# A hybrid decoder trunk on eight cores: the last out chunks and the norm by row block, and a key tile inside a pair's turn

**Profiler page.** How to read it: one execution, slowest core, us unless ns; L and a number is a source line. 1 busy time by engine, 2 the same in 40 slices (tenths; PEclk the granted TensorE clock), 3 DMA queues, 4 the chain that set the end, 5 groups by cost and what they waited for, 6 DMA issues and landing times.

```text
span 754.4 us, 9134 instructions; the slowest of 8 cores (749.9 to 755.5 us)
## 1 busy us (share of the span) xinstructions
PE 667.7 (89%) x3236; PEld 530.5 (70%) x3236; DVE 464.5 (62%) x844; ACT 377.0 (50%) x668; POOL 361.0 (48%) x339
## 2 busy tenths in 40 slices
PE   3997999799979989998277898899899999999995
PEld 2754766576868878876165676688777888888884
DVE  5876688878999969999979776534411111111114
ACT  3132422234867998887363345744644344444441
POOL 3111111100014688888714333334467687888873
PEclk9886888778989999999589899999999999999999
DMA  8943356153001111111302000058745456555511
GB/s 242 338 126 111 113 152 183 56 162 118 0 1 56 57 56 56 57 56 24 88 0 84 1 1 1 15 185 265 221 142 177 156 186 190 182 188 187 191 48 56
DMA packets 22780, 85.44 MB, mean 113 GB/s; under 512 B 2640, under 2 KB 5072, under 8 KB 20048
## 3 DMA queue, kind: packets, MB, share of 16 engines
q1 hardware_dynamic: 22736, 84.88, 35.9%
HBM read 73.33 MB, written 9.44 MB: 110 GB/s over the span
## 4 chain that ended last, share of the span: by engine, by line
PE 56%; DVE 26%; ACT 8%; issue 5%; POOL 3%; DMA 1%; DVEq 0%; POOLq 0%; SPq 0%; ACTq 0%
PE bank L1625 19%; PE bank L1616 10%; PE bank L1618 10%; PE bank L1617 10%; DVE hits_long L1284 5%; PE bank L1591 4%; PE bank L1765 2%; DVE area_d L1328 2%; ACT hits_short L806 2%; DVE stats L1023 1%; PE bank L1712 1%; ACT area_b L919 1%; POOL rstd L512 1%; DVE scores L1258 1%; POOL area_l_parts L672 1%
## 5 line engine op out<-in xcount | busy, mean ns | idle before, releaser
L1625 PE MATMUL bank<-area_a,area_b 128*128 128x256 f32 x512 | 114.0, 383 | 0.0
L1625 PEld LDWEIGHTS bank<-area_a,area_b 128*128 128x128 f32 x512 | 98.4, 193 | 13.7
L672 POOL TENSOR_TENSOR area_l_parts<-area_b,area_l_parts 128x1024 fp32r<-128x1024 f32 x36 | 86.4, 2422 | 22.6 <-ACT area_l_parts L910 22.6
L672 POOL TENSOR_TENSOR area_l_parts<-area_c,area_l_parts 128x1024 fp32r<-128x1024 f32 x34 | 80.8, 2404 | 26.2 <-ACT area_l_parts L910 26.2
L1625 PE MATMUL bank<-area_d,area_a 128*128 128x320 f32 x256 | 89.2, 514 | 0.0
L1616 PE MATMUL bank<-area_l_parts,keys_parts 128*128 128x512 f32 x208 | 82.1, 395 | 1.8 <-POOL area_l_parts L672 1.4
L1618 PE MATMUL bank<-area_l_parts,keys_parts 128*128 128x512 f32 x208 | 81.1, 390 | 0.0
L1617 PE MATMUL bank<-area_l_parts,keys_parts 128*128 128x512 f32 x208 | 81.0, 389 | 0.0
L1625 PEld LDWEIGHTS bank<-area_d,area_a 128*128 128x128 f32 x256 | 57.4, 230 | 24.9 <-issue 2.2
L1284 DVE TENSOR_SCALAR_CACHE_REDUCE hits_long<-scores,cand_i 128x2048 f16<-128x2048 f32 x31 | 72.7, 2345 | 1.0
L1530 DVE SCALAR_TENSOR_TENSOR area_d<-area_d,bank 128x256 f32<-128x256 f32 x22 | 9.3, 421 | 101.1 <-ACT area_d L997 101.1
(11 more groups left out here) (316 smaller groups left out, 1467.1 us busy)
## 6 DMA issues: line engine op xcount, KB each, us to landing
area_b<-in_ffn_w_up SPq DMA_DIRECT2D x22, 512.0 KB, 4.0
area_c<-in_ffn_w_up SPq DMA_DIRECT2D x22, 512.0 KB, 3.9
area_b<-in_x_seq SPq DMA_DIRECT2D x16, 512.0 KB, 8.0
h_spill<-area_a SPq DMA_DIRECT2D x8, 1024.0 KB, 6.3
area_a<-h_spill SPq DMA_DIRECT2D x8, 1024.0 KB, 6.0
area_b<-in_ffn_w_down SPq DMA_DIRECT2D x12, 512.0 KB, 3.3
area_c<-in_ffn_w_down SPq DMA_DIRECT2D x10, 512.0 KB, 3.5
ring<-in_w_out SPq DMA_DIRECT2D x8, 512.0 KB, 5.2
```

Source lines behind the costliest of these rows:

```text
L672: pool.tensor_tensor(low, ring_of(m)[0], high.bitcast(f32), ALU.subtract).then_inc(split_low, 1)
L1625: return pe.matmul(dst, left, right, start=start, stop=stop)
```

**Timings so far.**

| | us |
|---|---|
| median of 2 runs | 764.83 |
| the two runs | 757.85, 771.81 |
| profiled execution, its own time | 757.65 |
| its span, slowest core (core 2) | 755.5 |
| spans of the 8 cores | 749.9 to 755.5 |
| busy, page's core: PE | 667.7 (89%) |
| busy: DVE / ACT / POOL | 464.5 / 377.0 / 361.0 |

**Task.**

```python
def reference(x, p, positions, ...):
    h = layer_norm(x, ln_emb_g, ln_emb_b)
    proj = h @ w_in                                   # 1024 -> 2120
    u_s5, x_rg, g_rg, q, k, v, qi, ki, wi = jnp.split(proj, pts, axis=-1)
    y_s5 = s5_mixer(u_s5, ...)                        # diagonal state space
    y_rg = rglru_mixer(x_rg, g_rg, ...)               # conv(4), gated recurrence
    y_at = dsa_mixer(q, k, v, qi, ki, wi, positions)  # rope, indexer, top 256 keys, attention
    mix = jnp.concatenate([y_s5, y_rg, y_at], axis=-1) @ w_out
    h = layer_norm(ALPHA * h + mix, ln1_g, ln1_b)
    g_ff, u_ff = jnp.split(h @ ffn_w_up, 2, axis=-1)  # 2 * 2816
    ffn = (jax.nn.silu(g_ff) * u_ff) @ ffn_w_down
    ple = jax.nn.sigmoid(h @ ple_w_gate) * (p @ ple_w_proj)
    return layer_norm(ALPHA * h + ffn + ple, ln2_g, ln2_b)
```

**Change tried.** Three orders change; no arithmetic, size or buffer does.

- Front: of the second x pair's four turns, parts 0 and 1 are issued first, then key tile 0, then parts 2 and 3, then key tile 1.
- Out product: chunks 6 and 7 run as a pair, first both for row block 0, then both for row block 1. Each row block has its own aggregate and its own inverse root on GpSimd, one column each instead of two at once, and VectorE waits for them one by one.
- h1 turns: turns 0 and 1 stand ahead of the last of the four p products, 2 and 3 behind it, and ScalarE's copies follow that order. The high split of the second up chunk stands ahead of the gate's tanh instead of behind it.

```diff
--- before.py
+++ after.py
@@ -677,12 +677,13 @@
             split_until(0, 1)
             spread(1)
             split_until(1, EARLY)
-            pool.wait_ge(aggr_done, GT + R)
-            norm(GT, slice(0, R))
+            for r in range(R):
+                pool.wait_ge(aggr_done, GT + r + 1)
+                norm(GT + r, slice(r, r + 1))
             split_until(EARLY, len(CUT))
             for r in range(R):
 
-                col, n = slice(r, r + 1), GT + 1 + r
+                col, n = slice(r, r + 1), GT + R + r
                 pool.wait_ge(square_done, r + 1)
                 pool.tensor_scalar(var_eps[:, col], row_square[:, col], 1.0 / D, EPS, ALU.mult, ALU.add).then_inc(rstd_done, 1)
                 pool.wait_ge(rstd_done, 2 * n + 1)
@@ -963,20 +964,28 @@
                            ).then_inc(p_high, 1)
 
 
-            split_until(EARLY + 2)
-            for n in range(4):
+            def pp_half(n):
                 half, r = divmod(n, 2)
-                if n == 3:
-                    split_until(EARLY + 3)
                 act.wait_ge(pp_ready, n + 1)
                 act.activation(half_pp[:, r, half * 512:(half + 1) * 512], bank[4 + r][:, :], ACT.Copy, scale=0.5
                                ).then_inc(pp_taken, 1)
-            for k in range(4):
+
+            def h1_turned(k):
                 normed_turn(("h1", k), h1T, 2 * k, 2)
                 act.wait_ge(*consumed(("h1", k)))
                 act.activation(h1_pair[0][:, 2 * k:2 * k + 2, :], h1T[:, 2 * k:2 * k + 2, :], ACT.Copy
                                ).then_inc(h1_high, 1)
-            split_until(CUT_AT["up", 0] + 1)
+
+            split_until(EARLY + 2)
+            for n in range(3):
+                pp_half(n)
+            split_until(EARLY + 3)
+            for k in (0, 1):
+                h1_turned(k)
+            pp_half(3)
+            for k in (2, 3):
+                h1_turned(k)
+            split_until(CUT_AT["up", 0] + 2)
             for n in range(4):
                 r, half = divmod(n, 2)
                 act.wait_ge(pg_ready, n + 1)
@@ -1501,11 +1510,10 @@
             for r in range(R):
                 dve.wait_ge(mixed_ready, 2 * r + 2)
                 tile_stats(r, [bank[2 * r][:, :], bank[2 * r + 1][:, :]])
-            for r in range(R):
                 tile_aggr(r, GT + r + 1)
-            dve.wait_ge(rstd_done, 2 * (GT + 1))
             for half in (0, 1):
                 for r in range(R):
+                    dve.wait_ge(rstd_done, 2 * (GT + r + 1))
                     dve.tensor_scalar(rows[:, r, half * 512:(half + 1) * 512], bank[2 * r + half][:, :], mv[:, r, 0:1],
                                       rstd[:, r:r + 1], ALU.subtract, ALU.mult).then_inc(normed, 1)
             low_halves(EARLY, EARLY + 2)
@@ -1560,7 +1568,7 @@
             def row_out(r):
 
                 dve.wait_ge(out_scaled, r + 1)
-                dve.wait_ge(rstd_done, 2 * (GT + 2 + r))
+                dve.wait_ge(rstd_done, 2 * (GT + R + 1 + r))
                 dve.wait_ge(square_done, r + 1)
                 for half in (0, 1):
                     cols = slice(half * 512, (half + 1) * 512)
@@ -1597,11 +1605,11 @@
                     turn(label + (k,), [x_tile[(first + r) % 4][:, c * P:(c + 1) * P]
                                         for c in (2 * k, 2 * k + 1) for r in (0, 1)])
 
-            def block_turn(b):
+            def block_turn(b, parts=range(4)):
 
                 first = R * (b + 1)
                 pe.wait_ge(normed, first + 2)
-                for k in range(4):
+                for k in parts:
                     if b >= 2:
                         pe.wait_ge(*h_consumed(b - 1, k))
                     elif k >= 2:
@@ -1670,11 +1678,15 @@
                 turn(("key", g), [k_dup[g % 2][:, P * h:P * (h + 1)] for h in range(3)])
 
             for b in range(NB):
-                if b + 1 < NB:
+                if b == 0:
+                    block_turn(1, (0, 1))
+                elif b + 1 < NB:
                     block_turn(b + 1)
                 for k in (2, 3):
                     pe.wait_ge(*h_consumed(b, k))
                 for g in (2 * b, 2 * b + 1):
+                    if g == 1:
+                        block_turn(1, (2, 3))
                     if g >= 2:
                         pe.wait_ge(rope_summed, 2 * R + g - 1)
                         pe.wait_ge(v_taken, g - 1)
@@ -1877,34 +1889,51 @@
             pe.wait_ge(glu_tanh, 2)
             residual(own_hT, (3, 2), True)
             pe.wait_ge(mix_low, 4)
-            for k in range(KT):
-                w = chunk(CUT_AT["out"] + k)
-                for n in range(4):
-                    r, half = divmod(n, 2)
-                    first, ins = product(bank[n][:, :], [t[:, k, r * P:(r + 1) * P] for t in mix_pair],
+            def out_part(k, r, w):
+
+                for half in (0, 1):
+                    first, ins = product(bank[2 * r + half][:, :], [t[:, k, r * P:(r + 1) * P] for t in mix_pair],
                                          [t[:, half * 512:(half + 1) * 512] for t in w], False, k == KT - 1)
-                    if n == 0:
+                    if r == (k == KT - 1) and half == 0:
                         begun(first)
                     if k == KT - 1:
                         ins.then_inc(mixed_ready, 1)
 
+            for k in range(KT - 2):
+                w = chunk(CUT_AT["out"] + k)
+                for r in range(R):
+                    out_part(k, r, w)
+            last_pair = [(k, chunk(CUT_AT["out"] + k)) for k in (KT - 2, KT - 1)]
+            for r in range(R):
+                for k, w in last_pair:
+                    out_part(k, r, w)
+
+            def p_product(half, r):
+                w = chunk(CUT_AT["ple_p"] + half)
+                if half:
+                    pe.wait_ge(pp_taken, r + 1)
+                for k in (0, 1):
+                    first, ins = product(bank[4 + r][:, :], [t[:, k, r * P:(r + 1) * P] for t in pT_pair],
+                                         [t[:, k * 512:(k + 1) * 512] for t in w], k == 0, k == 1)
+                    if r == 0 and k == 0:
+                        begun(first)
+                ins.then_inc(pp_ready, 1)
+
+            def h1_turn(k):
+                turn(("h1", k), [rows[:, r, c * P:(c + 1) * P] for c in (2 * k, 2 * k + 1) for r in (0, 1)])
+
             pe.wait_ge(*consumed(("p",)))
             pe.wait_ge(o_normed, R)
-            for half in (0, 1):
-                w = chunk(CUT_AT["ple_p"] + half)
-                for r in range(R):
-                    if half:
-                        pe.wait_ge(pp_taken, r + 1)
-                    for k in (0, 1):
-                        first, ins = product(bank[4 + r][:, :], [t[:, k, r * P:(r + 1) * P] for t in pT_pair],
-                                             [t[:, k * 512:(k + 1) * 512] for t in w], k == 0, k == 1)
-                        if r == 0 and k == 0:
-                            begun(first)
-                    ins.then_inc(pp_ready, 1)
-
-            for k in range(4):
-                pe.wait_ge(normed, GT + 2 + 2 * (k // 2))
-                turn(("h1", k), [rows[:, r, c * P:(c + 1) * P] for c in (2 * k, 2 * k + 1) for r in (0, 1)])
+            p_product(0, 0)
+            p_product(0, 1)
+            p_product(1, 0)
+            pe.wait_ge(normed, GT + 2)
+            h1_turn(0)
+            h1_turn(1)
+            p_product(1, 1)
+            pe.wait_ge(normed, GT + 4)
+            h1_turn(2)
+            h1_turn(3)
             for k in range(KT):
                 w = chunk(CUT_AT["ple_g"] + k)
                 if k % 2 == 0:
```

**After the run.** New time over old: 0.9918, so faster.

| | before | after |
|---|---|---|
| median, us | 765.63 (10 runs) | 769.18 (11 runs) |
| lowest to highest, us | 757.18 to 801.73 | 750.68 to 777.99 |
| ratio of undisturbed runs | | 0.9918, 95% interval 0.9895 to 0.9941 |
| spans of the cores in the profiled execution, us | 749.9 to 755.5 | 741.0 to 775.2 |

By the ratio the kernel became 0.8% faster, about 6 us, within 2% of the time before.

What follows compares the result with a forecast made beforehand. TensorE was taken to lead the chain of waits and stand idle in two stretches, the front and behind the out product. 5.5 + 0.7 + 1.2 = 7.4 us off 757.7 gave 750.3 us, range 745 to 758.

Steps and rivals of the forecast that it cites:

- the front: Second x pair's turns: key tile 0 fills TensorE's hole; up to 6 us off, 5.5 us taken.
- the two terms behind it: Behind the out product: 0.7 us for sooner rows and one ScalarE copy less, 1.2 us for the earlier split.
- the slow stretch: Right behind the front hole: TensorE's granted clock is 0.50 for 4 us, so key tiles 0 and 1 take 12.24 us.
- the 6 us: Front: upper bound of the gain, key turn 0 starting about 68.5 instead of 74.6 us; 5.5 us was taken.
- Turns of h1: Behind the out product: rows come 0.7 us sooner, ScalarE loses one 0.49 us copy ahead of turns 0 and 1; 0.7 us.
- Early split of the second up chunk: Ahead of the gate's tanh: takes ScalarE and GpSimd work (2.38 us) off the second up chunk's path; 1.2 us.
- The rival of the forecast: Key tiles and index products: denser front draws clock 0.7 instead of 0.8, time near 762 us; no separate chance given.

**Why the forecast time was wrong and the relative gain came out near it.**

**The time itself.** The forecast was 750.3 us with a range of 745 to 758; the median of 11 runs is 769.18 us. The step that failed is the base of the sum: it took 7.4 us off 757.7 us, the time of the one profiled execution, and put at nothing, without a reason, executions in which the cores of a die are granted a lower clock for long, although one of the two times known was 771.81 us. The runs showed such executions often: 6 of the 11 took 769.18 to 777.99 us, with granted clocks of 0.88 to 0.92 on the slowest cores against 0.92 to 0.96 on the others, and 5 of 10 runs of the kernel before took 771.81 to 801.73 us. The median of the two known times as a base would not have been enough either: 764.83 less 7.4 is 757.4 us. Four of the 11 runs took 750.68 to 753.09 us, close to the 750.3 of the sum. That the median of the whole change lies above that of the kernel before (765.63 us) comes from 6 of 11 runs against 5 of 10; whether the change makes such runs more frequent is not shown.

**The relative gain.** 1.0% was forecast and 0.8% measured (ratio 0.9918, interval 0.9895 to 0.9941). That it came out so near is partly luck: the front was counted too high (5.5 us, where 4.4 were left at the out product, and 3.1 with the front alone), and the two terms behind it too low (0.7 and 1.2 us, where 2.3 and 1.7 were measured).

**Main cause.** Work was put into holes in which TensorE had stood idle, and with the holes went the slow clock behind them, about 2.2 us in the front and 1.6 us behind the out product. Averaged over the cores that can be read, the first key is ready 5.7 us earlier, 4.4 us are left of that at the out product, the stretch to the first ple_g tanh loses another 2.3 us and the one from there to the first up product 1.7 us. That is 8.4 us as a mean over single cores, against about 6 us (4.5 to 8.0 by the interval) in the time of the slowest core. Part of the difference lies in which cores were profiled: the spans of the four average 744.0 us, against 752.3 for the 14 before, while all cores of the executions without such a clock loss average 746.6 us (40 cores) against 753.5 (80 cores), which is 6.9 us.

**Front: 5.5 us forecast.** Up to the first keys the steps came as forecast: on a core at the same clock key tile 0 ends in the hole, turn 3 starts without a wait, and key turn 0 waits for its rope until 68.96 us (68.5 forecast; the 74.6 us that the forecast set against it is core 0's, and its core 2 had 74.92). VectorE then keeps that lead: on core 0 its statistics of the pair of x tiles that it takes up at 124.33 us before start at 118.70 us after, 5.6 us earlier, because it leads the chain there. What was missed is what happens once TensorE leads again, which is shown on this core. Core 0 after, and then core 0 before, the turns and the two key tiles behind them:

```profile
142.97 2.74 PE L1618 MATMUL bank<-ident,area_b 128*128 128x128 f32 x16
145.50 5.36 PE L1633 MATMUL bank<-area_d,area_a 128*128 128x320 f32 x16
151.03 4.47 PE L1633 MATMUL bank<-area_d,area_a 128*128 128x320 f32 x16
```

```profile
148.60 1.91 PE L1610 MATMUL bank<-ident,area_b 128*128 128x128 f32 x16
150.35 4.47 PE L1625 MATMUL bank<-area_d,area_a 128*128 128x320 f32 x16
154.99 4.47 PE L1625 MATMUL bank<-area_d,area_a 128*128 128x320 f32 x16
```

A dip of the clock that fell into VectorE's time before now falls on the turns and a key tile, and 1.7 us go (2.74 + 5.36 against 1.91 + 4.47). With the front alone the mean lead was 5.5 us at the first key, 4.1 at the last and at the first scan of the search, and 3.1 at the out product; with the whole change it was 5.7, 3.7, 4.1 and 4.4. Part of this fall is the mix of cores: compared with cores of the same clock in the key stage, the whole change's lead was 5.2 us at the first key and 5.0 at the last at 1.00, and 6.5 and 6.3 at 0.81; with the front alone it was 5.1 and 4.1, and 6.8 and 6.6. So about 1 us or less is lost up to the last key. Cores of one kernel differ by 4 us and more between the search and attention, so the last of these numbers is not known to better than about 1 us, and what sets that spread stays open.

**Clock or work in the front.** Eight idle matmuls in the hole of the kernel before, of key tile 0's size, brought the first key forward by 2.2 us; moving the tile itself brought 5.5. So about 2.2 us are clock and the rest is work: 2.8 us on the cores at 1.00 and 4.6 us on those at 0.81, where filling the hole brought 2.3 and 2.2 us. The forecast had the slow stretch (granted clock 0.50 for 4 us) and counted it rightly as part of the 6 us. The Trainium skill, in "TensorE: Matmul & The Clock Gate", section "What's actually happening", says that "the default state is throttled, and activity releases the throttle". This case's trace agrees: the kernel before shows 0.50 behind a hole with 1.46 of 6.60 us busy, and with the hole filled key tiles 0 and 1 took 8.78 instead of 10.98 us on core 0, at a granted clock of 1.00 there on all six cores that are not at 0.81 in the key stage.

**Turns of h1: 0.7 us forecast, 2.3 measured.** The forecast counted rows that come 0.7 us sooner and one copy less in ScalarE's way. 0.65 us for the norm by row block and 0.15 us for the order of turns and products were measured, so the size is met, but by another way, which is luck. The rows came 0.9 us sooner, yet with the turns behind the p products TensorE's turns started no sooner (4.6, 6.5 and 8.0 us behind out's last statistics, 4.6, 6.5 and 8.1 before). VectorE's first low part of h1, which stood on the chain before with 1.84 us and which the forecast does not name, took 1.00 us. The copy did bring the last turns forward by 0.4 us (7.6 instead of 8.0), but that low part then took 1.57 us, and 0.15 us are left. The term was mis-sized because it left out the clock, which the same text had read and priced in the front. Behind the turns core 0 of the kernel before ran the ple_g matmuls between 526.5 and 529.1 us at 0.43 us each instead of 0.23, and the cores with that dip took 1.6 us longer for the stretch than the two cores without it (30.7 against 29.1 us). With the last p product between turns 1 and 2 no core showed the dip. The count: in three traces with the old tail (the kernel before again, the front alone, the idle matmuls in the front) 24 of 24 cores show the dip, in the first trace of the kernel before 6 of 8, and in another trace of the front alone, on another chip, 3 of the 4 that can be read. In the whole change, and in it with the split undone, 0 of 16 do, nor do the 2 that can be read in the whole change without its front. With the turns moved back 2 of 4 do; with nine idle matmuls in their hole, 0 of 2 that can be read, and the stretch takes 28.7 to 28.8 us instead of 30.0, though TensorE does 2 us more.

**Early split of the second up chunk: 1.2 us forecast, 1.7 measured.** Undoing this one line in the whole change brought the 1.7 us back on all eight cores (13.7 against 12.0 us), with ScalarE's 1.06 us and GpSimd's 2.38 us on the chain again. The forecast subtracted something for the next chunk being nearly as late; it was not late: GpSimd subtracts it straight behind the second (4.76 us for the two), and TensorE was busy for 12.00 of the 12.00 us between the first ple_g tanh and the first up product.

**The other side.** The rival of the forecast was that a denser front draws a lower clock over the key tiles. Core 0 was granted 0.91, 0.91, 0.91 and 0.83 in the four stretches of 20 us from 95 us on, against 0.83, 0.87, 0.96 and 0.98 before. The mean is 0.89 against 0.91, and the losses are single dips that fall elsewhere, not a lower level. The lead at the first scan was 4.1 us, so the rival fell. Four of the 8 cores of this execution ran the key stage at 0.81, but only 2 of 8 did with the front alone, 2 of 8 with the whole change but the early split, and 2 of 8 in each of the two traces before, so the runs do not tie that level to the denser front.

**What to carry to other kernels.**

A hole in TensorE's work costs its own length and often the stretch behind it at the lower clock (here 1.6 and 2.2 us): price both wherever a hole is closed, and close it with work that exists already. Before a gain of a front stage is carried to the end, look for the engine that leads each later stage: what stays whole while VectorE leads can be lost where TensorE leads again. Compare cores that were granted the same clock in the stage in question: a mean over two kinds of core showed 3.7 us at the last key where either kind by itself showed 5.0 or more. A forecast of a time, not of a ratio, takes its base and its range from all times known, the slow ones too.

**What the hardware showed that was not expected.**

The same hole does not always cost clock. With the turns moved back, cores 1 and 2 ran at 0.68 and 0.69 behind it and cores 0 and 3 at 1.00, with the same 4.15 us busy in the five microseconds there. In the first trace of the kernel before, cores 3 and 6 were spared too.

With the hole closed, later dips of the clock stand elsewhere; that the one brought about the other is not shown. On core 0 the slow stretches that the kernel before had near 61, 99 and 130 us are found near 110, 127 and 144 us after the change, and only the last of them lay on the path.

Some cores ran the whole key stage at a clock of 0.81 and others at 1.00, either with dips. One key tile takes 5.43 us on the former and 4.47 us on the latter. Core 7 was one of the latter before and one of the former after, with no change in its work that would explain it.
